# ScalarE's order within a tick: other work first, then the scaling of a second-table row

## The diff under test

In ScalarE's loop over the ticks the call that scales the row of the second table moves behind the call that does the tick's mixer and embedding work. With `AHEAD = 1` the row scaled in tick t is the one that TensorE turns in tick t+1. The same instructions run with the same operands.

```diff
                 ended = ends_group(t - 1 - LAG)
                 if ended is not None:
                     copy_sum(ended, t - 1 - LAG)
+                work.run(t)
                 if 0 <= t + AHEAD - LAG < NROW:
                     scale(t + AHEAD - LAG)
-                work.run(t)
             work.run()
```

## The program it belongs to

```python
def peer_ffn(x, w_q, subkeys, u_tab, v_tab):
    ...
    def expert_block(args):
        xc, ec, gc = args
        act = jax.nn.gelu(jnp.einsum('thkd,td->thk', u_tab[ec], xc), approximate=False)
        return jnp.einsum('thk,thkd->td', gc * act, v_tab[ec])
...
def trunk(x, p, pos, s_gla, s_ret, s_hgrn, weights):
    ...
    for i in range(DEPTH):
        mix, sg, sr, sh = mixer_block(...)
        x = layer_norm(ALPHA * x + mix, ln1_g[i], ln1_b[i])
        x = layer_norm(ALPHA * x + peer_ffn(...), ln2_g[i], ln2_b[i])
        x = x + jnp.einsum('blp,pd->bld', p[i], ple_proj[i]) * jax.nn.sigmoid(
            jnp.einsum('bld,de->ble', x, ple_gate[i]))
```

## The kernel as it stood

| what | value |
|---|---|
| median of 3 runs | 3718.6 us (3712.68 to 3719.72) |
| profiled execution: time / span | 3717.71 us / 3715.9 us |
| TensorE matmuls busy | 2960.2 us, 80% |
| VectorE busy | 2532.2 us, 68% |
| ScalarE busy | 1694.3 us, 46% |
| GpSimd busy | 1996.3 us, 54% |
| DMA, whole span | 1270.41 MB, mean 342 GB/s |
| granted TensorE clock, mean share of full speed | 0.834 |
| scaling of second-table rows (L1267), ScalarE | 1148.4 us in 1,024 |
| turning them into Y (L828), TensorE | 1332.5 us in 8,192 |
| chain that ended last | TensorE 43%, VectorE 21%, DMA 13%, ScalarE 6%, GpSimd 6% |

### Its profile

One profiled execution on the slowest core, in us unless ns is written; L12 is line 12 of the kernel. 1 busy time (PEld: TensorE's weight loads), 2 busy tenths in 40 slices (PEclk: granted clock), 3 DMA queues, 4 the chain that ended last, 5 costly groups with the idle time before them and its releaser, 6 DMA issues.

```text
span 3715.9 us, 48848 instructions
## 1 busy us (share of the span) xinstructions
PE 2960.2 (80%) x17640; PEld 2403.0 (65%) x17640; DVE 2532.2 (68%) x6213; ACT 1694.3 (46%) x2088; POOL 1996.3 (54%) x2084
## 2 busy tenths in 40 slices
PE   8787597888888589788888579888898767687767
PEld 7566475676767477656777467667777556554555
DVE  2544879776567896857756896577747888846542
ACT  2230244555445444544644444555544556434544
POOL 0001455655665555755665655565666576657763
PEclk9778798987989689878889589988899778656877
DMA  5013898998999989988999989998999999989996
GB/s 189 35 54 120 302 360 326 403 331 328 398 410 395 365 332 368 407 341 319 378 410 405 391 301 361 349 387 318 367 410 410 407 377 396 406 342 409 410 411 248
DMA packets 331074, 1270.41 MB, mean 342 GB/s; under 512 B 38336, under 2 KB 39616, under 8 KB 313808
## 3 DMA queue, kind: packets, MB, share of 16 engines
q0 software_dynamic: 299520, 1090.65, 76.2%
q1 hardware_dynamic: 31312, 176.64, 12.2%
HBM read 1259.70 MB, written 7.44 MB: 341 GB/s over the span
## 4 chain that ended last, share of the span: by engine, by line
PE 43%; DVE 21%; DMA 13%; DVEq 7%; ACT 6%; POOL 6%; issue 5%; ACTq 0%; SPq 0%; POOLq 0%
PE A L532 14%; PE Y L828 11%; DMA GV<-in_vtab,IDX 7%; DVE GU L1790 6%; DMA GU<-in_utab,IDX 6%; PE D L749 4%; ACT GV L1267 3%; POOL GV L995 3%; POOL GU L995 3%; PE A L565 2%; PE A L725 2%; PE A L809 2%; PE D L584 2%; PE D L857 2%; DVEq L1698 1%
## 5 line engine op out<-in xcount | busy, mean ns | idle before, releaser
L828 PE MATMUL Y<-C,GV 128*128 128x128 f32 x8192 | 1332.5, 321 | 511.4 <-ACT GV L1267 489.3
L828 PEld LDWEIGHTS Y<-C,GV 128*128 128x128 f32 x8192 | 1126.2, 166 | 722.9 <-ACT GV L1267 627.9
L995 POOL DMA_INDIRECT GU<-in_utab,IDX x1024 | 984.9, 962 | 1038.4 <-DVE GU L1790 430.1
L1790 DVE SCALAR_TENSOR_TENSOR GU<-GU,XP 128x1024 f32<-128x1024 f32 x1024 | 1226.1, 1213 | 331.1 <-DMA GU<-in_utab,IDX 326.6
L1267 ACT ACTIVATE GV<-GV,WGT 128x1024 f32<-128x1024 f32 x1024 | 1148.4, 1142 | 609.7 <-DMA GV<-in_vtab,IDX 598.7
L995 POOL DMA_INDIRECT GV<-in_vtab,IDX x1024 | 981.1, 958 | 621.3 <-PE Y L828 386.4
L532 PE MATMUL A<-XT,WR 128*128 128x264 f32 (+1 forms) x2496 | 596.4, 396 | 27.4 <-ACT R L1233 13.7
L532 PEld LDWEIGHTS A<-XT,WR 128*128 128x128 f32 x2496 | 484.1, 198 | 103.6 <-issue 14.5
L749 PE MATMUL D<-WR,R 96*128 96x256 f32 (+3 forms) x800 | 185.1, 389 | 0.0
L749 PEld LDWEIGHTS D<-WR,R 96*128 96x128 f32 (+3 forms) x800 | 138.3, 176 | 37.3 <-issue 1.3
L809 PE MATMUL A<-WR,XT 128*128 128x256 f32 (+1 forms) x640 | 160.2, 408 | 0.7 <-ACT XT L1029 0.7
(11 more groups left out here) (204 smaller groups left out, 2844.3 us busy)
## 6 DMA issues: line engine op xcount, KB each, us to landing
WR<-in_wstream SPq DMA_DIRECT2D x96, 1024.0 KB, 7.9
WR<-in_wstream SPq DMA_DIRECT2D x36, 1280.0 KB, 9.7
GU<-in_utab,IDX POOLq DMA_INDIRECT x1024, 8.7
GV<-in_vtab,IDX POOLq DMA_INDIRECT x1024, 8.8
R<-in_lnp SPq DMA_DIRECT2D x14, 512.0 KB, 8.0
SS<-in_st_in SPq DMA_DIRECT2D x12, 384.0 KB, 6.4
out_st_s<-SS SPq DMA_DIRECT2D x12, 384.0 KB, 6.6
WR<-in_wstream SPq DMA_DIRECT2D x16, 256.0 KB, 6.8
```

The source lines that it names most:

```text
L828: last = nc.tensor.matmul(Y[:, c], row[:, c], ident, start=(j == 0 and k % 4 == 0), stop=(j == SLOTS - 1 and k % 4 == 3), is_transpose=True)
L995: pool.indirect_dma_start(ring[:, i % places, :], None, table, bass.IndirectOffsetOnAxis(ap=idx, axis=0)).then_inc(fetched[i % places], 16)
L1790: nc.vector.scalar_tensor_tensor(out=u, in0=u, scalar=1.0, in1=XP[:, :], op0=ALU.mult, op1=ALU.mult, accum_out=SCORE[:, g % 2, j:j + 1]) \
```

## On the chip

New time over old: 1.0825, so slower.

The changed kernel takes 4028.69 us (median of 4 runs, 4027.34 to 4029.79) against 3719.16 us in the same comparison: ratio 1.0825, 95% interval 1.0789 to 1.086, or 309.5 us more.

A forecast was written before the change was run, and what follows sets the result against it. TensorE was taken to set the pace in busy ticks, in a ring with ScalarE and the gather. 3718.6 + 310 (added waits) - 80 (already lost time) + 20 (VectorE waits) = about 3970 us, range 3830 to 4130 us.

The forecast's parts named there:

- The gap of one tick: In busy ticks TensorE stands idle after the projection until ScalarE has copied and scaled the next row: about 1.7 us.
- a busy tick that a tick without a product follows: There the kernel before already waited 0.85 us for its scaled row, so the net loss is about 0.9 us.
- The count of such ticks: Ticks where ScalarE waits for the same tick's product: some 65 in each of three mixers, 40 in embeddings, about 240.
- the forecast's price: Average loss per tick in which ScalarE waits for the same tick's product: 1.3 us, 310 us over about 240 ticks.
- What the gather hides: Part of the added wait falls into time TensorE already lost to rows late from the gather: a quarter, 80 us.
- Ticks whose work waits for VectorE: Ticks in which the work now ahead of the scaling waits for VectorE: about 20 us added.
- The way to a faster kernel: Copies held behind gather-waiting scalings leave earlier, feeding VectorE and free banks, while the gather hides the gap: near 3690 us; faster 0.04.

## Afterwards

### Why the prediction of slower was right, and which term was off

The time was forecast at 3970 us, in a range of 3830 to 4130 us; it came to 4028.69 us, 309.5 us above the kernel before where 251 us had been forecast.

**The cause: the lead of one tick was used up by ScalarE's wait.** In tick t ScalarE scales the row that TensorE needs in tick t+1 (its turn of that row into Y), and in many ticks it also empties a PSUM bank that TensorE fills with a product in the same tick. Before, ScalarE scaled the row while TensorE was still at the product of tick t, and then waited for that product. After, it waits first, copies for 0.38 us and scales for 1.14 us while TensorE has nothing to do. In a stretch of such ticks the round of a projection and a turn went from 4.33 to 6.06 us, and over the whole run TensorE's wait for scaled rows went from 489.3 to 776.3 us. What shows the cause is the kernel that keeps the changed order and scales one row further ahead: 3708.97 us against 3717.84 us, with that wait at 470.5 us and the round at 4.33 us again.

The Trainium skill, page "PSUM — Partial Sum Buffer", section "Engine vs sequencer instructions", says that the queues of ScalarE, VectorE and GpSimd are strictly first in, first out. The trace agrees: ScalarE sat idle for 4.64 us in front of a copy whose product wasn't ready, and the scaling behind it, which then ran without a wait of its own, didn't pass it. One such row, scaled at 2158.74 us, had landed at 2131.66 us.

**The gap of one tick** was forecast at about 1.7 us in a run of busy ticks: 0.2 us until the copy starts, 0.28 us until the scaling starts, 1.14 us of scaling and 0.1 us of hand-over. Measured: 6.06 - 4.33 = 1.73 us, 1.51 us of it a wait before the turn and 0.22 us that count as TensorE's busy time. With the changed order only in the 128 busy ticks that another busy tick follows, 126 more waits behind products came in at 1.42 us each, near the 1.51 us. The time lost was 141.1 us, 1.10 us a tick, because the waits that came from the gather shrank by 40.7 us, and some other idle time of TensorE too. For a busy tick that a tick without a product follows, about 0.9 us had been forecast; the other 171 busy ticks come out at (327 - 179) / 171 = 0.87 us of wait each, if the parts add up. Both prices held.

**The count of such ticks** was the mis-sized term. 240 were counted, 65 in each of three mixers and the rest in the embeddings; the program has 299, namely 89, 75 and 90 in the mixers and 45 in the embeddings. Most likely products of the recurrence and the head norms were left out: without any of them 221 remain. With the changed order in these 299 ticks alone the kernel took 3999.16 us, 281.3 us more than before: 0.94 us a tick, after what other waits hide. The forecast had 310 us less 80 us over 240 ticks, or 0.96 us each. 299 x 0.96 + 20 = 307 us would have met the measured 309.5 us. Before what is hidden is taken off, the forecast's price was 1.3 us a tick; the waits behind products grew by 327 us, and 0.22 us of busy time at each of 193 more waits makes about 42 us (an estimate), together 1.2 us a tick.

**What the gather hides** was guessed at 80 us. The waits of the turns that came from the gather shrank by 67 us, from 271.9 to 205.0 us. Why not by more isn't shown. In the busy stretch the DMA moved 411 GB/s before and 297 GB/s after, with the same 1270.41 MB over the whole run, so the rows not asked for then have to be fetched later. About 52 us more were hidden in TensorE's other idle time, which the sum left out.

**Ticks whose work waits for VectorE** were given 20 us. With the changed order only in the ticks without a product the kernel took 3736.66 us, 18.8 us more.

**The clock** plays no part in the gap of the busy ticks: the granted clock was 1.00 of full speed (2.4 GHz) in both busy stretches. The mean was about the same too, 0.834 before and 0.836 after, but over a longer run. Reckoned with the two levels, 1.00 and 0.50 of full speed, it stood at 1.2 GHz for about 1234 us before and 1321 us after (an estimate from the means and spans). A turn took 1.97 us at 1.2 GHz (at 2074.97 us in the changed kernel) and 1.09 us at 2.4 GHz, and 2,718 of the 8,192 matmuls of the turns started at 1.2 GHz where 2,476 had before. TensorE's matmuls were busy 75.5 us longer, 2960.2 to 3035.7 us; some 33 us of that are left beside the 42 us above, and the sum had nothing for them. How much of them lies in the 309.5 us isn't shown.

**The way to a faster kernel**, copies that leave sooner because they no longer stand behind a scaling that waits for the gather, did not show. ScalarE's wait for the gather fell from 598.7 to 445.9 us, most likely because it came later to rows that had landed meanwhile. VectorE wasn't served sooner, as far as its waits show: those for ScalarE rose from 279.1 to 462.6 us. TensorE's wait for the copies of the query projections, its largest for a copy of ScalarE, was 13.7 us before and 13.7 us after, so earlier copies had little to free there.

### What to carry to other kernels

On an engine that works in order, put what another engine needs next in front of what this engine must wait for, or give it a whole step more of lead; either one was enough here (3719 and 3709 us against 4029 us). To price a new order, look in the busy steps for the idle time behind which a short instruction was hidden: once it follows that wait, it adds up to its length and the hand-overs to such a step, 1.73 us in the busy stretch here. Part of that is hidden in time lost anyway, so that 0.94 us was left in the mean of 299 steps. Count all the steps that have such a wait, from the program's stages and not from the few largest lines of the profile: the count, 240 in place of 299, made the sum too small, and not the price of a step.
